# Half-slot release of the weight buffers, and the splits' place in the FFN's up stage

### What does this kernel compute?

```python
def swiglu(x, w_in, w_out):
    gate, up = jnp.split(x @ w_in, 2, axis=-1)      # (256, 1024) @ (1024, 2 * 2816)
    return (jax.nn.silu(gate) * up) @ w_out         # (256, 2816) @ (2816, 1024)

for layer in range(DEPTH):                          # in both blocks
    x = x + 0.5 * swiglu(rms(x, norm_a), ffn_w_in_a, ffn_w_out_a)
    x = x + mixer(rms(x, norm_m))
    x = x + 0.5 * swiglu(rms(x, norm_b), ffn_w_in_b, ffn_w_out_b)
```

### Which lines change?

A second counter, `first_half_done`, is raised by TensorE after the last matmul that reads the first half of a slot. ScalarE's split into a first half waits for that counter instead of `slot_done`, except where the incoming slot is of the wide kind (`k11`) and the outgoing one is not. In the up stage ScalarE's order becomes: split of the gate slot's first half, gate's copy, split of its second half, first exp, split of the up slot's first half, ln, second exp, h's copy, split of the up slot's second half. VectorE's low splits move to match. The number of instructions with data is the same.

```diff
--- before.py
+++ after.py
@@ -302,6 +302,7 @@
     hi_done = sem("hi_done")
     lo_done = sem("lo_done")
     slot_done = sem("slot_done")
+    first_half_done = sem("first_half_done")
     evac_done = sem("evac_done")
     const_in = sem("const_in")
     const_late = sem("const_late")
@@ -728,6 +729,7 @@
     @block.tensor
     def _(pe):
         pe.sem_inc(slot_done, 2)
+        pe.sem_inc(first_half_done, 2)
 
         def products(n, n2, par, kind, hi, lo, fill, bank, wait_x=None, mid=None):
 
@@ -746,8 +748,10 @@
                         nc.tensor.matmul(out, whi[:, par, w], lo[:, k, :], start=False, stop=False)
                         mm = nc.tensor.matmul(out, wlo[:, par, w], hi[:, k, :], start=False, stop=k == total - 1 and m == 1)
                 k += 1
-                if half == 0 and mid:
-                    mid()
+                if half == 0:
+                    mm.then_inc(first_half_done, 1)
+                    if mid:
+                        mid()
             mm.then_inc(slot_done, 1)
 
         def wide_products(n, n2, par, kind, moving, fill, bank, waits, first=True, last=True, chunk0=0, mid=None):
@@ -821,11 +827,14 @@
                     for c in range(KC):
                         mm = chunk(k, c)
                     if half == 0:
+                        mm.then_inc(first_half_done, 1)
                         mid()
             if m == NPAIR - 1:
                 mid()
                 for c in range(KC):
-                    chunk(2 * m, c)
+                    even = chunk(2 * m, c)
+                    if c == KC - 1:
+                        even.then_inc(first_half_done, 1)
                     mm = chunk(2 * m + 1, c)
                     if c % 2 and c < KC - 1:
                         mm.then_inc(out_ready, 1)
@@ -1212,9 +1221,10 @@
 
             if kind is None:
                 return
-            act.wait_ge(slot_done, n + 1)
+            wider = isinstance(n, int) and n > 1 and kind == "k11" != kinds[n - 2]
             for half in halves:
                 off, size, _ = HALVES[kind][half]
+                act.wait_ge(slot_done if half or wider else first_half_done, n + 1)
                 act.wait_ge(w_arrived[2 * par + half], 16 * n2 + 16)
                 nc.scalar.activation(whi[:, par, off:off + size], raw[:, 2 * par + half, :size], ACT.Copy).then_inc(hi_done, 1)
 
@@ -1253,20 +1263,16 @@
                 act.wait_ge(slot_done, at(st, i, 0)[0] + 3)
                 act.wait_ge(gr_done, p + 1)
                 nc.scalar.activation(pair(gate[:, :]), wide(UP_BANKS[0], 0), ACT.Copy).then_inc(gate_copied, 1)
+                split_high(*ahead_of(st, i, 0), (1,))
                 if first:
-                    split_high(*ahead_of(st, i, 0), (1,))
                     stage_norm(f"up{f}")
-                    split_high(*ahead_of(st, i, 1), (0,))
                 act.wait_ge(gate_made, p + 1)
                 nc.scalar.activation(gate_e[:, :], gate[:, :], ACT.Exp, scale=-1.0).then_inc(gate_exp, 1)
-                if not first:
-                    split_high(*ahead_of(st, i, 0), (1,))
+                split_high(*ahead_of(st, i, 1), (0,))
                 act.wait_ge(gate_den, p + 1)
                 nc.scalar.activation(gate_e[:, :], gate_e[:, :], ACT.Ln).then_inc(gate_ln, 1)
                 act.wait_ge(gate_ln, p + 1)
                 nc.scalar.activation(gate_s[:, :], gate_e[:, :], ACT.Exp, scale=-1.0).then_inc(sig_ready, 1)
-                if not first:
-                    split_high(*ahead_of(st, i, 1), (0,))
                 act.wait_ge(slot_done, at(st, i, 1)[0] + 3)
                 act.wait_ge(hT_ready, p + 1)
                 nc.scalar.activation(pair(h[:, :]), wide(UP_BANKS[1], 0), ACT.Copy).then_inc(h_copied, 1)
@@ -1665,9 +1671,8 @@
 
             def body(i):
                 p = FPAIRS * f + i
-                first, last = [isinstance(i, int) and i == n for n in (0, FPAIRS - 1)]
-                if first or last:
-                    split_low(*ahead_of(st, i, 0), (0,))
+                first = isinstance(i, int) and i == 0
+                split_low(*ahead_of(st, i, 0), (0,))
                 dve.wait_ge(gate_copied, p + 1)
                 nc.vector.tensor_tensor(pair(gate[:, :]), wide(UP_BANKS[0], 1), pair(gate[:, :]), ALU.add).then_inc(evac_done, 1)
                 if first:
@@ -1675,18 +1680,13 @@
                     stage_norm(f"up{f}")
                 dve.wait_ge(evac_done, st["fill"] + 2 * i + 3)
                 nc.vector.tensor_tensor(pair(gate[:, :]), pair(gate[:, :]), r_of(e), ALU.mult).then_inc(gate_made, 1)
-                if first:
-                    split_low(*ahead_of(st, i, 1), (0,))
-                elif not last:
-                    split_low(*ahead_of(st, i, 0), (0,))
+                if not first:
+                    split_low(*ahead_of(st, i, 0), (1,))
                 dve.wait_ge(gate_exp, p + 1)
                 nc.vector.tensor_scalar(gate_e[:, :], gate_e[:, :], EXP_MAX, 1.0, ALU.min, ALU.add).then_inc(gate_den, 1)
-                if not first:
-                    split_low(*ahead_of(st, i, 0), (1,))
+                split_low(*ahead_of(st, i, 1), (0,))
                 dve.wait_ge(h_copied, p + 1)
                 nc.vector.tensor_tensor(pair(h[:, :]), wide(UP_BANKS[1], 1), pair(h[:, :]), ALU.add).then_inc(evac_done, 1)
-                if not first:
-                    split_low(*ahead_of(st, i, 1), (0,))
                 dve.wait_ge(gs_done, p + 1)
                 dve.wait_ge(evac_done, st["fill"] + 2 * i + 4)
                 nc.vector.tensor_tensor(h[:, :], h[:, :], gate_s[:, :], ALU.mult).then_inc(h_made, 1)
```

### What does the profiler show before the change?

How to read it: one execution, slowest core, us unless ns; L and a number is a source line. 1 busy time by engine, 2 the same in 40 slices (tenths; PEclk the granted TensorE clock), 3 DMA queues, 4 the chain that set the end, 5 groups by cost and what they waited for, 6 DMA issues and landing times.

```text
span 2303.0 us, 39174 instructions
## 1 busy us (share of the span) xinstructions
PE 2235.2 (97%) x14055; PEld 1981.7 (86%) x14055; DVE 1625.9 (71%) x1891; ACT 1247.3 (54%) x1687; POOL 675.2 (29%) x547
## 2 busy tenths in 40 slices
PE   7999988999999999999999999999999999998998
PEld 6888888888888899999888888899888888887887
DVE  6776797777777766666777677653877677686774
ACT  5654554665565455554565466454565466445663
POOL 3421653342342211110342243200442144122431
PEclk9999899999999999999999999999999999999999
DMA  6665642466556554444466556544556556533563
GB/s 193 184 209 183 207 162 92 152 184 212 155 184 212 174 165 143 141 148 143 138 185 211 160 182 200 179 133 128 156 182 212 161 173 202 181 110 105 185 207 105
DMA packets 371154, 387.89 MB, mean 168 GB/s; under 512 B 11334, under 2 KB 366031, under 8 KB 371056
## 3 DMA queue, kind: packets, MB, share of 16 engines
q1 hardware_dynamic: 357104, 369.14, 51.6%
q10 hardware_dynamic: 13952, 17.41, 2.4%
HBM read 376.02 MB, written 10.49 MB: 168 GB/s over the span
## 4 chain that ended last, share of the span: by engine, by line
PE 69%; DVE 14%; ACT 8%; issue 7%; POOL 1%; ACTq 1%; DMA 0%; DVEq 0%; POOLq 0%
PE ps L768 31%; PE ps L769 16%; DVE wlo L1614 5%; PE ps L745 4%; PE ps L747 4%; PE ps L746 4%; ACT whi L1219 4%; DVE gate_e L1683 2%; DVE xg L1632 1%; PE ps L982 1%; PE ps L888 1%; ACT gate_e L1265 1%; DVE gate L1672 1%; PE ps L810 1%; PE ps L933 1%
## 5 line engine op out<-in xcount | busy, mean ns | idle before, releaser
L768 PE MATMUL ps<-xg,whi 128*128 128x512 f32 x2816 | 1007.6, 401 | 19.0 <-DVE xg L1632 7.0
L1614 DVE TENSOR_TENSOR wlo<-raw,whi 128x1024 fp32r<-128x1024 f32 (+2 forms) x652 | 886.5, 1374 | 134.7 <-ACT whi L1219 132.1
L1219 ACT ACTIVATE whi<-raw 128x1024 fp32r<-128x1024 f32 (+2 forms) x652 | 713.2, 1111 | 385.4 <-PE ps L769 250.6
L769 PE MATMUL ps<-xg,wlo 128*128 128x256 f32 x2816 | 789.8, 280 | 0.0
L768 PEld LDWEIGHTS ps<-xg,whi 128*128 128x128 f32 x2816 | 529.2, 188 | 168.4 <-DVE wlo L1614 19.3
L769 PEld LDWEIGHTS ps<-xg,wlo 128*128 128x128 f32 x2816 | 532.4, 189 | 0.2
L768 PE MATMUL ps<-hT,whi 128*128 128x512 f32 x1408 | 488.6, 392 | 0.0
L769 PE MATMUL ps<-hT,wlo 128*128 128x256 f32 x1408 | 393.6, 280 | 0.0
L768 PEld LDWEIGHTS ps<-hT,whi 128*128 128x128 f32 x1408 | 264.3, 188 | 58.5
L769 PEld LDWEIGHTS ps<-hT,wlo 128*128 128x128 f32 x1408 | 264.3, 188 | 0.0
L2119 POOL TENSOR_TENSOR gate_r<-gate,r 128x512 f32<-128x512 f32 x88 | 180.9, 2055 | 207.8 <-DVE gate L1677 207.8
(11 more groups left out here) (251 smaller groups left out, 2884.9 us busy)
## 6 DMA issues: line engine op xcount, KB each, us to landing
raw<-in_ffn_w_in SPq DMA_DIRECT2D x352, 512.0 KB, 3.5
raw<-in_ffn_w_out SPq DMA_DIRECT2D x64, 768.0 KB, 4.9
raw<-in_ffn_w_out SPq DMA_DIRECT2D x64, 640.0 KB, 5.2
raw<-in_w_kv SPq DMA_DIRECT2D x48, 512.0 KB, 4.3
raw<-in_a_w_in SPq DMA_DIRECT2D x32, 512.0 KB, 4.8
raw<-in_b_w_q SPq DMA_DIRECT2D x24, 512.0 KB, 4.0
raw<-in_sb_w_qkv SPq DMA_DIRECT2D x24, 512.0 KB, 3.6
bias_by_distance<-bias_rows ACTq DMA_DIRECT2D x12, 768.0 KB, 5.0
```

The lines of the kernel that those rows point to most:

```text
L768: nc.tensor.matmul(out, whi[:, par, w], both, start=first and k == 0, stop=False)
L769: mm = nc.tensor.matmul(out[:, 0:T], wlo[:, par, w], both[:, 0:T], start=False, stop=last and k == total - 1)
L1219: nc.scalar.activation(whi[:, par, off:off + size], raw[:, 2 * par + half, :size], ACT.Copy).then_inc(hi_done, 1)
L1614: nc.vector.tensor_tensor(wlo[:, par, off:off + size], raw[:, 2 * par + half, :size], whi[:, par, off:off + size].bitcast(F32), ALU.subtra ...
```

### How long did it take before?

| what | value |
|---|---|
| measured time, median of 3 (lowest to highest) | 2304.43 us (2303.62 to 2304.70) |
| profiled execution, its own span | 2303.0 us |
| TensorE matmul busy | 2235.2 us, 97% |
| TensorE weight loads busy | 1981.7 us, 86% |
| VectorE busy | 1625.9 us, 71% |
| ScalarE busy | 1247.3 us, 54% |
| GpSimd busy | 675.2 us, 29% |
| low split of the weights (L1614), VectorE, 652 times | 886.5 us, mean 1374 ns |
| high split of the weights (L1219), ScalarE, 652 times | 713.2 us, mean 1111 ns |
| HBM traffic | 168 GB/s over the span |

### Faster or slower?

The changed kernel took 2279.43 us, the median of four executions (2275.14 to 2284.67); the kernel before took 2304.56 us beside it (2303.62 to 2305.21). The profiled execution is the 2275.14 us one, with a span of 2273.4 us against 2303.0 us.

The account below looks back on a forecast made before the run. The prediction took TensorE to bound the kernel almost everywhere, held back in the up stages by an 11.44 us elementwise chain. From 2304.4 us it took 18 (middle pairs), 3 (wait for h's addition) and 1 (earlier release): 2282 us, range 2272 to 2293.

Parts of the forecast that it names:

- A ring of elementwise work of 11.44 us a pair: Up stages: a repeating ScalarE and VectorE chain takes 11.44 us a pair, while TensorE needs only 11.30 or 11.10 us.
- That breaks the ring: Up stages: with the splits moved, the repeating ScalarE and VectorE chain no longer holds TensorE back and TensorE becomes the bound.
- the lead of the splits: Up stages: laid out with the earlier durations, the splits for a slot end about 4 us ahead of their use.
- The middle pairs: Eight up stages, about 80 of 88 pairs: 0.14 to 0.34 us saved each, 11 to 27 us, likely near 18.
- TensorE's wait for h's addition after a stage's first pair: Up stages: 6.1 us in 7 waits should shrink by about half, saving 3 us.
- 1 or 2 us gained in the attention and HGRN stages through the earlier release: Attention and HGRN stages: starting high splits once their half is read may save 1 or 2 us; the sum counts 1.
- The strongest way to the other side: Up stages: up slot's split ahead of ln waits for TensorE, h's copy slips, pairs grow 0.1 us, 2312 us; slower: 0.03.

### Why was the prediction right, and where its terms were off?

The prediction was 2282 us, in 2272 to 2293, and faster by over 0.2% with a chance of 0.93; measured were 2279.43 us. The main cause of the gain is the place of the splits in program order. In the kernel before, a ring, that is a closed chain of work over ScalarE and VectorE in which each pair waits for the one before, took 11.44 us for a pair of slots (one of the gate, one of the up product), and TensorE needs only 32 steps for it, 11.10 or 11.31 us, as it steps at 0.347 or 0.353 us. With the new order the ring takes 10.91 us, and TensorE sets the pace. With the order alone and every split still waiting for its whole slot the kernel took 2285.9 us; with the release alone it took 2300.5 us and its pairs stayed at 11.43 us; the kernel before took 2304.4 us beside both.

The timelines show what left the ring. Before, a high split on ScalarE stood between the second exp and h's copy, and a low split on VectorE between h's addition (L1687) and the product for h (L1692):

```profile
77.66 0.63 ACT L1267 ACTIVATE gate_s<-gate_e 128x512 f32<-128x512 f32 x1
78.20 1.04 ACT L1219 ACTIVATE whi<-raw 128x1024 fp32r<-128x1024 f32 x1
79.14 0.58 ACT L1272 ACTIVATE h<-ps 128x512 f32<-128x512 f32 x1
```

```profile
79.75 0.69 DVE L1687 TENSOR_TENSOR h<-ps,h 128x512 f32<-128x512 f32 x1 [1.67 <-ACT h L1272]
80.36 1.22 DVE L1614 TENSOR_TENSOR wlo<-raw,whi 128x1024 fp32r<-128x1024 f32 x1
81.49 0.68 DVE L1692 TENSOR_TENSOR h<-h,gate_s 128x512 f32<-128x512 f32 x1
```

After, the copy follows the exp at once, the high split was made while VectorE worked on the gate, and the product for h waits only for GpSimd's product of the gate:

```profile
76.32 0.63 ACT L1275 ACTIVATE gate_s<-gate_e 128x512 f32<-128x512 f32 x1
76.86 0.58 ACT L1278 ACTIVATE h<-ps 128x512 f32<-128x512 f32 x1
```

```profile
77.10 1.30 POOL L2122 TENSOR_TENSOR gate_s<-gate_r,gate_s 128x512 f32<-128x512 f32 x1 [1.75 <-ACT gate_s L1275]
78.52 0.69 DVE L1692 TENSOR_TENSOR h<-h,gate_s 128x512 f32<-128x512 f32 x1 [0.35 <-POOL gate_s L2122]
```

From the second exp's start to the product for h it was 81.49 - 77.66 = 3.83 us and is 78.52 - 76.32 = 2.20 us, 1.63 us less. The rest of the ring grew, since VectorE now makes a low split ahead of the gate's addition. VectorE's rows of the product for h and of the gate's addition behind it, before and after:

```profile
70.05 0.69 DVE L1692 TENSOR_TENSOR h<-h,gate_s 128x512 f32<-128x512 f32 x1
...
72.96 0.69 DVE L1672 TENSOR_TENSOR gate<-ps,gate 128x512 f32<-128x512 f32 x1 [1.09 <-ACT gate L1255]
```

```profile
78.52 0.69 DVE L1692 TENSOR_TENSOR h<-h,gate_s 128x512 f32<-128x512 f32 x1 [0.35 <-POOL gate_s L2122]
...
82.55 0.68 DVE L1677 TENSOR_TENSOR gate<-ps,gate 128x512 f32<-128x512 f32 x1
```

It was 2.91 us from one to the other and is 4.03 us, 1.12 us more. Together that is the half microsecond.

Point by point:

- **A ring of elementwise work of 11.44 us a pair holds TensorE back in the up stages: right.** If so, 0.66 us more work in the ring costs as much per pair, and in the kernel before it did: one more exp a pair made pairs of 12.09 us and 2360.4 us.
- **"That breaks the ring", so that TensorE becomes the bound: half right.** TensorE did become the bound, but the ring was shortened by 0.53 us, not opened. The prediction took the lead of the splits, about 4 us ahead of their use, for the slack. The lead is there: in the changed kernel's seventh up stage a low split ended at 1829.35 + 1.67 = 1831.02 us, 4.7 us before the gate slot that used it began near 1835.7 us. But a lead is spent once, and the ring is paid in every pair; its slack is 11.09 - 10.91 = 0.18 us, or 0.40 us at the slower pace. That the ring came out below TensorE's pace, and by so little, was in part luck: the prediction states no new length for it. One more exp of 0.63 us a pair in the changed kernel brought it to 2306.2 us, all the gain gone.
- **The middle pairs, 11 to 27 us, likely near 18: a size off.** The prediction gave each of these pairs 0.14 to 0.34 us. The up stages gave back 33.1 us in the profiled execution, about 26 of it here, inside the range and above the likely value. In the second FFN's up stage it was 4.45 us, of which some 1.0 us belongs to the first pair and the rest to the ten that follow (10 x 0.35 = 3.5 us). That execution had seven of eight up stages at the fast pace (0.347 us a step), and the 18 us had taken both paces to occur about equally.
- **TensorE's wait for h's addition after a stage's first pair, 6.1 us in all, halved: too small.** It fell to 0.4 us. With the slower step that follows each such wait, that is about 1 us a stage, some 7 us instead of 3. It is the order on both engines that does it: with that alone the wait was 0.6 us, with ScalarE's order alone it rose to 9.3 us, and with the release alone it fell to 3.2 us.
- **1 or 2 us gained in the attention and HGRN stages through the earlier release: wrong in sign where it can be read.** The dilated attention took 327.00 us before and with the order alone, 329.28 us with the whole change and 329.29 us with the release alone. With the release VectorE's low splits start ahead of GpSimd's squares there, and 21 of the 24 squares take over 1.9 us, where 1 of 24 did before; TensorE's weight loads wait for squares 12 times instead of 4 (3.1 instead of 1.5 us), and its matmuls on them fall behind by 0.16 to 0.26 us at a time, twelve times. The HGRN stages show nothing either way, as the first of them varied between 193.1 and 202.4 us from trace to trace.
- **The strongest way to the other side did not happen.** It had the up slot's first split, ahead of ln on ScalarE, slip with its wait for half a slot of TensorE, so that every pair grows by 0.1 us. Even in the kernel whose splits wait for the whole slot the pairs of the second FFN's up stage took 10.9 us until they had caught up with TensorE, and TensorE was not held up.

So the forecast of 22 us came near the measured 25.1 us partly because errors cancel: the up stages gave 12 us more than it had for them in the profiled execution, and the rest of the kernel lost where it had a gain. The distance between that execution's 29.6 us and the median's 25.1 us lies in executions that have no trace. Two things vary by as much: TensorE's pace (a section below), by 2.0 to 2.6 us a stage, and the first HGRN stage, which took 193.1 us in the trace where its mean granted clock was 0.929 and 202.4 us where it was 0.890. Which of the two it was stays open.

The place of an instruction is worth time here because the one behind it waits for it. With the same instructions and nothing but one engine's order changed, the kernel took 2294.8 us (ScalarE's) and 2426.4 us (VectorE's) against 2301.3 us. In the latter VectorE's denominator began at 82.44 us, behind a low split, though the exp that it reads had ended at 80.32 us. The Trainium skill, "TensorE: Matmul & The Clock Gate", section "Architectural detail: the array is 16× 32×32, not 1× 128×128", states that the queues of ScalarE and VectorE are strictly first in, first out; the trace agrees.

### What carries over to other kernels?

When a wait-free bound (here 32 steps of 0.347 us) lies just below a measured period, follow the chain once round, and ask of each piece whether its result is needed there. Taking the splits out of the stretch between the second exp and the product for h gained 0.8%, and releasing their buffer 2.8 us earlier 0.1%. Then add up the new chain, too: another one, here over GpSimd, can lie just under the old one. Change the order on both engines together: a producer's order without its consumer's gave about half the gain here (0.4% against 0.8%), and the consumer's alone cost 5%. And look at stages that the change was not aimed at: the earlier release cost 2.3 us in the dilated attention. Measure slack by adding work to the ring, since how far ahead a buffer is filled says nothing about it.

### What did the runs show of the hardware?

TensorE has two paces in the up stage, at the same granted clock. Windows of 11 us of the changed kernel: each engine's busy time with its instructions in brackets, granted clock, DMA share, GB/s.

```profile
1680.00:1691.00 11.00, 11.00 (x65) 9.55 (x64) 9.29 (x10) 7.53 (x11) 4.80 (x3) 1.00 0.63 197
620.00:631.00 11.00, 11.00 (x65) 9.64 (x64) 9.29 (x10) 7.39 (x11) 4.89 (x4) 1.00 0.64 194
```

In the first TensorE steps every 0.353 us and in the second every 0.347 us; the granted clock is 1.00 (2.4 GHz) in both, and TensorE waits in neither. In the traces of the kernel before and of the changed one the pace changed only where TensorE had waited and started again, and then lasted until the next wait; the changed kernel's last 100 steps ran at one pace in each of its eight up stages, 0.353 us in the sixth and 0.347 us in the others. Down stages ran at 0.347 us in every kernel here. A ring slower than both hid the difference; now it costs 2.0 to 2.6 us a stage. What sets the pace was not found.

A VectorE low split takes longer beside GpSimd. VectorE's and GpSimd's rows of the changed kernel:

```profile
80.95 1.68 DVE L1620 TENSOR_TENSOR wlo<-raw,whi 128x1024 fp32r<-128x1024 f32 x1 [0.60 <-ACT whi L1229]
...
83.87 1.22 DVE L1620 TENSOR_TENSOR wlo<-raw,whi 128x1024 fp32r<-128x1024 f32 x1
```

```profile
80.25 1.30 POOL L2124 TENSOR_TENSOR hT<-h,hT 128x512 f32 x1 [1.85 <-ACT hT L1281]
```

The split that starts while GpSimd makes the product hT takes 1.68 us, the one that starts alone 1.22 us; over the whole trace 72 splits that started inside this product took 1.66 to 1.73 us and 225 with GpSimd idle 1.20 to 1.23 us. The new order put it there, ahead of the gate's addition and on the ring, where 0.46 us of the 1.12 us that this stretch grew by are GpSimd's doing. The Trainium skill, "SBUF — State Buffer", section "SBUF: two separate sides", states that a VectorE operation with two SBUF inputs and a GpSimd operation that reads SBUF take one pair of ports in turn, for whole instructions. The trace agrees nearly: GpSimd ended at 80.25 + 1.30 = 81.55 us, and the split ended at 82.63 us, 1.08 us later, a little less than the 1.22 us that it takes alone.

The denominator, an operation of VectorE on the ring, loses more beside GpSimd than this split does. It takes 1.5 us in 80 of 88 pairs of the changed kernel, where it starts during GpSimd's product gate_r (2.21 us), and 0.4 us in 81 of 88 pairs of the kernel with VectorE's order alone, where it starts after that product has ended. The changed kernel's rows:

```profile
84.03 2.22 POOL L2119 TENSOR_TENSOR gate_r<-gate,r 128x512 f32<-128x512 f32 x1 [2.49 <-DVE gate L1682]
85.01 1.53 DVE L1686 TENSOR_SCALAR gate_e<-gate_e 128x512 f32<-128x512 f32 x1
```

That is over 1 us on a ring of 10.91 us. No run here took out this alone.
